# Moving top-k selection parts into the LRU stage, and the splits of v, k and q earlier, in a one-core hybrid encoder step

### What is the reference?

```python
u = hn @ w_in                                  # 1024 -> 5192 columns: xa, za, q, k, v, zb, iq, ik, iw
h, h_last = rg_lru(causal_conv(xa), ...)       # a scan over positions, 8 channel blocks
ya = rms_norm(h, g_a) * silu(za)
score = sum_heads(relu(iq . ik) * iw)          # indexer, block-causal mask
_, idx = lax.top_k(score, topk)                # 256 keys a query (prompt), 144 (sample)
p = softmax(q . k[idx] * HEAD_DIM ** -0.5)     # 8 query heads, 2 key heads
o = p @ v[idx]
yb = rms_norm(o, g_b) * silu(zb)
x + gate * (concat(ya, yb) @ w_out)            # then a last rms_norm
```

### Which lines change?

The selection is dealt out anew: 17 bit passes run ahead of the LRU, and slots inside it take 17 parts, three of them in the first slot, none in the last. So all bit passes, the closing part and two rankings (tiles 2 and 8) run inside or ahead of the LRU, and five rankings behind it. The early two rankings get buffers of their own (over `kv_rows`, so they wait for its stores). ACT splits v behind the z_b set 2 (it was 3), and POOL writes `v_lo` ahead of the split of block 5's weights rather than behind block 6's. The load of k stands one step earlier in the DMA queue, cached k is transposed ahead of set 5 rather than behind it (changing places with the sums of squares and the transposed last rows), k is split by ACT at step 4 rather than 5 and by POOL likewise, and the load of the first q stands two places earlier in the queue.

```diff
+RANK_TILES = (2, 8, 7, 6, 5, 4, 3)
+EARLY_RANKS = 2
 PICK_PARTS = TOP_BIT + 2 + len(PICK_TILES)
-BITS_BEFORE_LRU = 16
-PARTS_IN_SLOT = [0, 1, 0, 1] + [1] * 12
+BITS_BEFORE_LRU = 17
+PARTS_IN_SLOT = [3, 1, 1, 1] + [1] * 11 + [0]
...
+    early_rank = at("early_rank", [P, 640], F32, z.end)
+    early_eq = at("early_eq", [P, 640], BF16, z.end + nbytes([P, 640], F32))
     kv_rows = z.take("kv_rows", [P, 2, NT, P], F32)
...
                 sp.wait_ge(kv_out[1], 64)
+                sp.wait_ge(bias_done, EARLY_RANKS)
                 sp.dma_start(v_raw[:, 0:8, :], a["v_prompt"].rearrange(
...
             load_w(J_ZB + 4, ZB + 4 * P)
             store_zb(0)
             store_ya(7)
             load_values()
             for m in range(1, 4):
                 load_w(J_ZB + 4 + m, ZB + (4 + m) * P)
                 store_zb(m)
-            load_keys()
-            for m in range(4, 6):
-                store_zb(m)
+                if m == 2:
+                    load_keys()
+            store_zb(4)
+            load_q(0)
+            store_zb(5)
...
-            load_q(0)
             store_zb(6)
             load_q(1)
...
             for m in range(1, KT):
                 scale_zb(m)
-                if J_ZB + 3 + m < J_END:
-                    split_w(J_ZB + 3 + m, (J_ZB + 3 + m) % 2)
-                if m == 3:
+                if m == 2:
                     pool.wait_ge(v_hi_done, 2)
                     pool.tensor_tensor(v_lo[:, 0:12, :], v_raw[:, 0:12, :], f32(v_hi[:, 0:12, :]),
                                        ALU.subtract).then_inc(v_lo_done, 1)
...
-                if m == 5:
+                if J_ZB + 3 + m < J_END:
+                    split_w(J_ZB + 3 + m, (J_ZB + 3 + m) % 2)
+                if m == 4:
                     pool.wait_ge(k_hi_done, 1)
                     pool.tensor_tensor(k_lo[:, 0, :], k_raw[:, 0, :], f32(k_hi[:, 0, :]), ALU.subtract).then_inc(k_lo_done, 1)
...
                 read_zb(m, S_ZB + m)
-                if m == 3:
+                if m == 2:
                     act.wait_ge(v_in, 48)
...
                 if m == 4:
-                    act.wait_ge(ssa_ready, 1)
...
                     act.wait_ge(k_in, 64)
                     for g in range(NKV):
...
                     nc.scalar.activation(k_hi[:, :, :], k_raw[:, :, :], ACT.Copy).then_inc(k_hi_done, 1)
+                if m == 5:
+                    act.wait_ge(ssa_ready, 1)
...
+            pe.wait_ge(ck_in, 16)
+            for g in range(NKV):
+                if g == 1:
+                    pe.wait_ge(gate_read, 1)
+                for t in range(4):
+                    x = nc.tensor.transpose(ps[:, 6 + g, P * t:P * (t + 1)], cache_k_rows[:, t, P * g:P * (g + 1)], ident[:, :])
+                x.then_inc(ck_t, 1)
+            project(J_ZB + 5, S_ZB + 5, (J_ZB + 5) % 2)
             pe.wait_ge(hsq_step, 17)
+            pe.wait_ge(ck_read, 2)
             for i in range(NT):
...
             nc.tensor.transpose(ps[0:64, 7, 0:P], lasts[:, :, :].rearrange("p v b -> p (v b)"), ident[:, :]).then_inc(lasts_ready, 1)
-            project(J_ZB + 5, S_ZB + 5, (J_ZB + 5) % 2)
-            pe.wait_ge(ck_in, 16)
-            for g in range(NKV):
...
-            def rank_ties(i):
+            def rank_ties(i, early):
...
-                eq, rank = tie_eq[0:r, 0:n], tie_rank[0:r, 0:n]
+                eq, rank = (early_eq, early_rank) if early else (tie_eq, tie_rank)
+                eq, rank = eq[0:r, 0:n], rank[0:r, 0:n]
+                if early:
+                    for q in range(2):
+                        dve.wait_ge(kv_out[q], 64)
...
-                    rank_ties(PICK_TILES[n - TOP_BIT - 2])
+                    rank_ties(RANK_TILES[n - TOP_BIT - 2], n - TOP_BIT - 2 < EARLY_RANKS)
```

More of the change, by code:

```diff
@@ L757, in load_values, with load_q @@
                     "l b (s p) g d -> p (l b s) (g d)", p=P)).then_inc(ck_in, 16)
+            def load_q(p_):
+                i, g = PASSES[p_]
+                t0, rows_ = tile_at(i)
+                if p_ == 0:
+                    sp.wait_ge(k_lo_done, 1)
+                    sp.wait_ge(k_lo_dve, 1)
+                    for s in range(2):
+                        sp.wait_ge(staged[s], 16 * 4)
+                if p_ >= 1:
+                    sp.wait_ge(q_lo_done, p_)
+                heads = slice(GROUP * g, GROUP * (g + 1))
+                sp.dma_start(q_raw[:, :, 0:rows_],
+                             q_s[heads, :, t0:t0 + rows_].rearrange("h p t -> p h t")).then_inc(q_in[g], 16)
             load_w(J_ZB + 4, ZB + 4 * P)
@@ L784, in load_wo @@
                 sp.dma_start(wo_raw[:, k % 2, :], w_out[k]).then_inc(wo_in[k % 2], 16)
[L786 to L800, removed]
             def load_zb(p_):
@@ L1349, in _ @@
                     nc.scalar.activation(k_hi[:, :, :], k_raw[:, :, :], ACT.Copy).then_inc(k_hi_done, 1)
+                if m == 5:
+                    act.wait_ge(ssa_ready, 1)
+                    nc.scalar.activation(ssq[:, 1, 0:8], ps[:, 6, 0:16:2], ACT.Copy).then_inc(ssa_read, 1)
+                    nc.scalar.activation(ssq[0:T_SAMPLE, 1, 8:9], ps[0:T_SAMPLE, 6, 16:17], ACT.Copy).then_inc(ssa_read, 1)
+                    act.wait_ge(lasts_ready, 1)
+                    nc.scalar.activation(lasts_t[:, :], ps[0:64, 7, 0:P], ACT.Copy).then_inc(lasts_read, 1)
                 if m == 6:
@@ L1676, in _ @@
             pe.wait_ge(lru, 57)
-            pe.wait_ge(gate_read, 1)
             nc.tensor.transpose(ps[0:64, 7, 0:P], lasts[:, :, :].rearrange("p v b -> p (v b)"), ident[:, :]).then_inc(lasts_ready, 1)
-            project(J_ZB + 5, S_ZB + 5, (J_ZB + 5) % 2)
-            pe.wait_ge(ck_in, 16)
-            for g in range(NKV):
[L1683 to L1686, removed]
             project(J_ZB + 6, S_ZB + 6, (J_ZB + 6) % 2)
@@ L1742, in _ @@
                 if c == 1:
-                    pe.wait_ge(ck_read, 2)
+                    pe.wait_ge(ssa_read, 2)
+                    pe.wait_ge(lasts_read, 1)
                     pe.wait_ge(k_lo_done, 1)
```

### What did one profiled run look like?

How to read it: one execution, slowest core, us unless ns; L and a number is a source line. 1 busy time by engine, 2 the same in 40 slices (tenths; PEclk the granted TensorE clock), 3 DMA queues, 4 the chain that set the end, 5 groups by cost and what they waited for, 6 DMA issues and landing times.

```text
span 1100.3 us, 15848 instructions
## 1 busy us (share of the span) xinstructions
PE 1011.0 (92%) x5658; PEld 901.0 (82%) x5658; DVE 764.7 (70%) x1679; ACT 503.7 (46%) x845; POOL 389.7 (35%) x247
## 2 busy tenths in 40 slices
PE   6989898999999999999999984988899699999995
PEld 3679767999989999999999983666777578888873
DVE  1577698999994269999999994656676436543345
ACT  4433366412223677777763224666767424111111
POOL 0122366411212255555556541234332323222120
PEclk9989999999999999999999997999999899999998
DMA  9612001222324122222225222333332327232221
GB/s 295 206 43 68 20 1 41 80 79 79 115 68 120 43 82 83 82 83 83 82 62 175 80 83 95 84 92 96 97 97 74 99 59 239 73 119 87 77 67 57
DMA packets 128284, 100.79 MB, mean 92 GB/s; under 512 B 12177, under 2 KB 119201, under 8 KB 128225
## 3 DMA queue, kind: packets, MB, share of 16 engines
q1 hardware_dynamic: 128224, 100.04, 30.9%
HBM read 74.04 MB, written 25.99 MB: 91 GB/s over the span
## 4 chain that ended last, share of the span: by engine, by line
PE 72%; DVE 12%; issue 6%; ACT 5%; DMA 2%; SPq 1%; POOL 1%; ACTq 0%; DVEq 0%
PE ps L590 21%; PE ps L591 21%; PE ps L592 21%; PE ps L1765 2%; PE ps L1495 2%; DMA q_raw<-q_scratch 1%; PE ps L1480 1%; DVE tie_rank L2117 1%; PE ps L1590 1%; DVE bias L2048 1%; DVE tie_eq L2120 1%; PE ps L1658 1%; PE ps L1591 1%; DVE scores L2112 1%; DVE pt_lo L2257 1%
## 5 line engine op out<-in xcount | busy, mean ns | idle before, releaser
L590 PE MATMUL ps<-h_hi,w_hi 128*128 128x364 f32 (+1 forms) x984 | 325.7, 331 | 4.8 <-DVE h_lo L1951 4.1
L591 PE MATMUL ps<-h_lo,w_hi 128*128 128x364 f32 (+1 forms) x984 | 324.5, 330 | 0.0
L592 PE MATMUL ps<-h_hi,w_lo 128*128 128x364 f32 (+1 forms) x984 | 324.3, 330 | 0.0
L909 POOL TENSOR_TENSOR w_lo<-w_raw,w_hi 128x1024 fp32r<-128x1024 f32 (+1 forms) x41 | 101.2, 2468 | 309.3 <-ACT w_hi L1102 239.4
L2048 DVE TENSOR_SCALAR_CACHE_REDUCE bias<-scores,thr,pick 128x1024 bf16<-128x1024 f32 (+6 forms) x217 | 210.5, 970 | 0.0
L590 PEld LDWEIGHTS ps<-h_hi,w_hi 128*128 128x128 f32 (+1 forms) x984 | 184.7, 188 | 6.5 <-issue 4.2
L591 PEld LDWEIGHTS ps<-h_lo,w_hi 128*128 128x128 f32 (+1 forms) x984 | 184.9, 188 | 1.4
L592 PEld LDWEIGHTS ps<-h_hi,w_lo 128*128 128x128 f32 (+1 forms) x984 | 184.7, 188 | 0.7
L1117 ACT ACTIVATE stage<-ps 128x364 f32<-128x364 f32 (+1 forms) x66 | 29.6, 472 | 142.2 <-PE ps L592 134.3
L1021 POOL TENSOR_TENSOR y_lo<-y_raw,y_hi 128x1024 fp32r<-128x1024 f32 (+1 forms) x18 | 42.7, 2371 | 124.7 <-ACT y_hi L1374 124.7
L1102 ACT ACTIVATE w_hi<-w_raw 128x1024 fp32r<-128x1024 f32 (+1 forms) x41 | 43.2, 1054 | 55.1 <-PE ps L592 52.5
(11 more groups left out here) (261 smaller groups left out, 2096.7 us busy)
## 6 DMA issues: line engine op xcount, KB each, us to landing
w_raw<-in_w_in SPq DMA_DIRECT2D x40, 512.0 KB, 4.6
w_mod_raw<-in_w_mod SPq DMA_DIRECT2D x8, 1024.0 KB, 12.3
y_raw<-y_scratch SPq DMA_DIRECT2D x16, 512.0 KB, 4.4
wo_raw<-in_w_out SPq DMA_DIRECT2D x10, 512.0 KB, 4.9
q_scratch<-stage SPq DMA_DIRECT2D x8, 546.0 KB, 3.6
y_scratch<-y_a SPq DMA_DIRECT2D x8, 546.0 KB, 3.5
zb_scratch<-stage SPq DMA_DIRECT2D x8, 546.0 KB, 3.8
x_in<-in_x_prompt SPq DMA_DIRECT2D x8, 512.0 KB, 8.3
```

The costliest lines, as they stand in the source:

```text
L590: nc.tensor.matmul(out, w_part_hi, x_hi, start=first, stop=False)
L591: nc.tensor.matmul(out, w_part_hi, x_lo, start=False, stop=False)
L592: return nc.tensor.matmul(out, w_part_lo, x_hi, start=False, stop=last)
L909: pool.tensor_tensor(w_lo[:, slot, :, 0:width], w_raw[:, slot, :, 0:width], f32(w_hi[:, slot, :, 0:width]), ALU.subtract).then_inc(w_lo_do ...
```

### How long did it take before?

| | before |
|---|---|
| time, median of 3 runs | 1101.74 us (1100.93 to 1103.54) |
| the profiled execution | 1102.07 us, span 1100.3 us |
| PE busy | 1011.0 us (92%) |
| DVE busy | 764.7 us (70%) |
| ACT busy | 503.7 us (46%) |
| POOL busy | 389.7 us (35%) |
| DMA | 100.79 MB, mean 92 GB/s |

### Faster or slower?

The edit saved 1.0% of the run time.

| | before | after |
|---|---|---|
| time, median of 4 runs | 1101.34 us (1100.52 to 1103.54) | 1092.48 us (1089.40 to 1093.23) |
| ratio | | 0.9897, 95% interval 0.9864 to 0.9930 |
| span of the profiled execution | 1100.3 us | 1091.5 us |
| PE's longest wait for `q_lo` | 15.4 us | 4.7 us |
| DVE begins its half of `k_lo` | 663.50 | 652.83 |

The change gained 8.9 us, where 14.5 us were forecast.

The account below looks back on a forecast made before the run. DVE's list behind the LRU was taken to set the end, with PE out of sets. Removing PE's 15.4 us wait, less 1 us of delay, gave about -14.5 us, or 1087 us, between 1082 and 1095.

Parts of the forecast that it names:

- The mechanism: Between z_b sets and attention: PE waits 15.4 us for the first `q_lo` because DVE is still selecting; that whole wait goes.
- the list: DVE's work behind the LRU: loses 15.9 us of bit passes and about 8.1 us of rankings, reaching `k_lo` about 24 us sooner.
- Parts moved into the LRU may cost 1 or 2 us: LRU steps: moved parts have to fit into DVE's waits there; a delay of 1 or 2 us may come through.
- The earlier v and k let k be there in time: Ahead of attention: earlier v and k splits let k be there when DVE reaches `k_lo`, near 640.
- Nothing new of size behind it: Attention, behind PE's 15.4 us wait: no new loss of size appears, as attention just moves up.

### Why the gain was real but smaller than forecast

**The mechanism was right.** The prediction said that PE stands still for 15.4 us ahead of attention because DVE is still selecting, and that parts taken off DVE's list behind the LRU shorten that wait. The list ended 10.7 us sooner and the wait fell by 10.7 us, to 4.7 us. The new dealing of the selection alone took 1090.87 us and the moves of v, k and q alone 1100.09 us, with the wait still 15.4 us: the gain of 8.9 us is the selection's, but for a 0.2% by which the moves alone lay lower and which no trace explains.

**The term that failed is the list: 10.7 us instead of 24.** The prediction took the bit passes (15.9 us) and the two last rankings (8.1 us) off DVE's list behind the LRU at the price that they had where they stood, and left the rest at its own. The rest grew by 13.3 us: the last LRU step ended 8.1 us later (594.81 against 586.75), and the five rankings behind it took 58.0 us (594.81 to 652.83), where the same five had taken 52.7 us (602.69 to 655.43). The cause is GpSimd. A ranking's instruction that starts while a GpSimd instruction runs is held until that ends, unless it counts into an accumulator: `scores` over 896 columns took 7.3 us, until the 6.8 us of `v_lo` had ended (0.68 us with GpSimd nearly idle). The counts of the bit passes are not held. With GpSimd made nearly idle behind the LRU the same five rankings took 32.1 us, the wait was gone, and the kernel took 1082.78 us; that run left out the remainders of v, of half of k and of most of the last z_b weights, and most of z_b's scaling.

So the change took from behind the LRU the work that is never held there: the passes had filled time in which GpSimd was at work, and with them gone the rankings slid forward into that time and were held. With all passes moved and no ranking moved the list ended only 6.2 us sooner, not 15.9, counted from the LRU's first scan; the two rankings that then stood first took 18.3 us. And the two rankings that stood last had run free, in 8.5 us, behind GpSimd's last instruction (it ended at 650.8); inside the LRU, with GpSimd at work, they took 21.6 us, delayed the last step, and were worth the other 10.7 - 6.2 = 4.5 us instead of 8.1.

That the time still fell inside the range, 1082 to 1095 us, owes something to luck: the list was to end 24 us sooner where 15.4 would have done, and this margin of 8.6 us took up most of the 13.3 us that were missing, so that only 4.7 us of wait were left.

The Trainium skill, page "SBUF — State Buffer", section "Who interferes with whom", has this rule: DVE and GpSimd share one pair of SBUF ports as an exclusive lock for a whole instruction, taken by `tensor_scalar` in its two-port modes (not by the form that also writes out its accumulator), and instructions with two SBUF inputs contend with GpSimd's reads. The traces agree: with most of GpSimd's work taken away the plain form of `tensor_scalar` (`scores`) fell from 3059 to 1055 ns, the two-input `tie_eq` from 1690 to 959 ns, and the form with the accumulator stayed at 1013 ns.

**"Parts moved into the LRU may cost 1 or 2 us".** The bit passes cost nothing: with all passes and no ranking moved, the last `y_a` ended 201.5 us behind the LRU's first scan, as before (588.75 - 387.27 and 586.75 - 385.28). With the rankings it was 8.1 us later. Without them DVE waited 16.7 us in the last step; the two rankings would have fit there at 8.5 us and did not at 21.6, so DVE came 4.8 us late to the step's next instruction (583.04 against 578.26). The step's own scan and `y_a` then ran beside GpSimd and took 4.33 and 3.13 us instead of 2.43 and 1.35. PE had no wait in the LRU in either case, so this cost only DVE's list.

**"The earlier v and k let k be there in time".** Not needed: without these moves the kernel took 1090.87 us, and `k_lo` came at 653.55 instead of 652.83.

**"Nothing new of size behind it".** Off by 2.4 us. PE's first score product came 670.83 - 660.08 = 10.75 us sooner, the first head group's `o_norm` only 693.15 - 684.85 = 8.30 us sooner. Both kernels come out of the wait at a granted clock of 0.50 (1.2 GHz). Before, PE's clock was back at 1.00 (2.4 GHz) for the rest of that stretch; after, it fell a second time. Windows of 2.5 us after (window, its length, busy us and instructions of PE, PEld, DVE, ACT and POOL, then PEclk, DMA share and GB/s; PEclk, third from the right, is the one to read):

```profile
672.50:675.00 2.50, 1.65 (x10) 1.18 (x9) 0.15 (x1) 0.00 (x0) 1.75 (x2) 1.00 0.86 263
675.00:677.50 2.50, 0.61 (x4) 0.29 (x2) 1.19 (x4) 1.80 (x2) 0.00 (x0) 0.80 1.00 346
677.50:680.00 2.50, 2.47 (x8) 2.38 (x9) 1.16 (x5) 1.89 (x6) 0.00 (x0) 0.50 0.67 192
680.00:682.50 2.50, 2.50 (x11) 2.10 (x10) 0.60 (x3) 1.70 (x6) 0.22 (x1) 0.50 0.00 0
```

The same point of the work before, ten us later:

```profile
685.00:687.50 2.50, 0.84 (x5) 0.52 (x3) 1.03 (x2) 1.65 (x2) 0.00 (x0) 1.00 0.96 336
687.50:690.00 2.50, 2.32 (x14) 2.09 (x15) 1.70 (x8) 2.43 (x8) 0.00 (x0) 1.00 0.74 218
```

A matmul of this stretch takes 0.52 us at the lower level and 0.34 at the higher, and 8 instead of 14 started in a window. The lead was still 685.84 - 675.68 = 10.16 us at the first `pt_hi_last`, just ahead of the two slow windows, and 8.30 us just behind them. The rows point to the clock for most of the 2.4 us; no run isolates it. Behind the first group the lead stays at 8 to 10 us to the end: the first output products of the second half stand 933.8 - 925.0 = 8.8 us apart, as the spans do.

### What carries over to other kernels?

Before work is moved off a list that ends last, look at what runs beside it on the other engines: instructions that are not held there cost little to leave, and those that slide into their place may be held. Two engines that hold each other up stretch each other's lists (here 58.0 us of rankings that took 32.1 with the other engine nearly idle), so a part is priced by where it will stand and not by where it stood. The sharpest check is to take the other engine's work away and to see which instructions shrink.

### What did the runs show of the hardware?

The hold goes both ways: GpSimd's own `stage` scaling of 128x1092 took 2.00 us at 618.81 and 3.99 us at 602.40, where a scan of DVE's had begun before it, at 600.23. A stop of PE of 4.7 us seems to have cost more than its length. With GpSimd nearly idle behind the LRU the wait was gone and PE's clock stayed at 1.00 from 655 to 690. The first score product came 660.08 - 656.31 = 3.8 us sooner and the first `o_norm` 684.85 - 674.87 = 10.0 us sooner, although this execution reached the LRU 1.0 us later (first scan at 386.25 against 385.23). Of the further gain, the shorter waits for GpSimd's `q_lo` and DVE's row maxima are a part that was not measured apart.
